# A paired plan for the first merge step, and a third seven-product block in the last three bodies

## The chip, the core and the metric

One core of a Trainium2 chip runs the whole program. The metric is device time in microseconds of one launch. The kernel is written in Bass: every engine has its own instruction list (PE is TensorE, DVE VectorE, ACT ScalarE, POOL GpSimd, SP the queue that issues most transfers), and engines meet only through semaphores that count up.

## The reference

A decoder layer over 256 tokens of width 2048, in float32. Cut to what matters here:

```python
h = rmsnorm(x, norm_g)
proj = h @ w_in                      # q, k, v, z of branches A (12 heads), B (8); f; q, z of M (4); gates gl
oa, ob = dilated_mixture(qa, ka, va), forgetting_attention(qb, kb, vb, log_f)
om = attention(qm, km, vm)           # km, vm from the memory tokens
ua = (oa * silu(za)) @ w_proj_a      # 1536 -> 2048;  ub from 1024, um from 1024
g = sigmoid(gl.reshape(B, S, 3, 2048) + b_gate)
merged = g[:, :, 0] * ua + g[:, :, 1] * ub + g[:, :, 2] * um
return x + merged @ w_out
```

## The kernel before

**Tiling.** All large products have the 256 tokens (two tiles of 128) on one side and a weight of 512 columns (a *chunk*) on the other; the contraction runs over tiles of 128 rows. A product is done in three passes, high by high, high by low and low by high part, so each weight must be split: ACT copies it to `whi` (1024 elements per partition, two tiles, at a time), DVE subtracts to get `wlo`. The splits of two tiles for one chunk are a *unit*. A chunk unit is 12 matmuls (2 rows tiles x 2 token tiles x 3 passes).

**The rings.** Raw weights land in four slots of four tiles (`raw`, 1 MB each, `RING` = 4), issued by SP. The split halves lie in four slots of one unit each, so ACT may start on unit u only once PE is through unit u-4 (`unit_used`), DVE follows ACT (`hi_done`), PE needs `hi_done` for its first pass and `lo_done` for its second. SP issues a load once DVE has split the last unit that used its slot: `FREED` holds, for each load, the count of `lo_done` that frees it. SP works in order: a load whose wait is not met holds back all later ones.

**Seven-product blocks.** Where two chunks are computed from the same tokens, two row tiles x two chunks x two token tiles are eight products; a Winograd-style *block* does them with seven. It costs sums of weights on DVE: `t13` (L1536, 1024 wide), then two 512-wide sums (L1544, L1546), all in `weight_sums`, which runs ahead of the unit's own split. A block is four units of 3, 6, 6 and 6 matmuls (21 in place of 24), whose splits are 512, 1024, 1024 and 1024 wide (7 tiles in place of 8), in place of two chunk units. Its products are folded at the end on DVE (`values_folded`, `fold_products`).

**Plans.** A `Plan` lists the order of units of a pair of chunks as a string: `0` and `1` are a chunk unit of the first and second chunk, `s` a block; `loads` is the order in which its 1 MB loads are issued. `c` is a load of four row tiles of one chunk, `s` one of two row tiles of both chunks (two transfers of 512 KB, L597 and L598), which a block uses; `b` is the same for a chunk unit of each chunk. `ends`, derived from these, is the last unit that reads each load.

**Stages.** Seven *bodies* (group 0 for A, 1 and 2 for M, 3 to 6 for A and B), then four *merges* of one 512-column chunk of `merged` each, then the output in two pairs. A body has chunks q, k, v, z, the first two in steps 0 to 15; in bodies 3 to 6 v and z are a pair by plan `VALUES`, with two blocks, in steps 16 to 35. Beside them each body does the attention of the group before it: scores at step 1 and probabilities times values at step 14 on PE, and gate outputs (`gate_output`), transposes, and norms of its own q and k on DVE at fixed step numbers (`U_...`). q and k are turned by way of DRAM: DVE transposes 32x32 blocks (L1228), SP writes four pieces (L525, 128 KB each), waits, reads back (L529); then ACT and DVE split (L948, L1342). Merges 1 to 3 (`merge`) have gates 0 and 1 as a pair with four blocks (plan `GATES`), then gate 2, then the projections of M, A and B. The first merge (`merge_first`) has no pair: gate 2, gate 0, gate 1, M, A, B, 42 chunk units in a row, since its first half still has the attention of group 6 beside it.

## Time and profile before

| | |
|---|---|
| median of 3 runs | 1153.64 us (1153.19 to 1154.48) |
| the profiled execution | 1153.32 us, span 1151.5 us, so 1.8 us lie around the span |
| busy PE / DVE / ACT / POOL | 1144.2 / 887.1 / 599.6 / 44.0 us |
| granted TensorE clock | 1.00 in all slices |
| transfers | 276.13 MB, mean 240 GB/s |

The profile is of one execution. Busy time of a pipelined engine overlaps a little with that of the next instruction; what an instruction really takes in a queue of its like is the distance between two starts, and that is what is used below.

### The profile page before, as it was taken

Reading aid. Unit: us, or ns where it says so; the run is one execution under the profiler, and the core shown is the slowest. Engines: PE = TensorE matmul, PEld = TensorE weight load, DVE = VectorE, ACT = ScalarE, POOL = GpSimd, SP = SyncE. Lnnn points to the kernel's source line nnn. Section 1 sums busy time; section 2 is a strip of 40 time slices with the busy share of each in tenths; the row PEclk is TensorE's granted clock in tenths of the full one; section 3 lists DMA queues with packets and bytes.
Section 4 is the critical chain, followed back from the end, with each engine's and each line's share of the span. In section 5 each row is a group of like instructions: output and inputs, shape, how many; then the busy total and the mean of one; then the engine's idle time right before and its main releaser. Section 6 shows DMA issues by size and latency. Waiting matters only on the chain.

```text
span 1151.5 us, 13899 instructions
## 1 busy us (share of the span) xinstructions
PE 1144.2 (99%) x5229; PEld 951.6 (83%) x5229; DVE 887.1 (77%) x1128; ACT 599.6 (52%) x743; POOL 44.0 (4%) x37
## 2 busy tenths in 40 slices
PE   8999999999999999999999999999999999999998
PEld 7788888888888888888888888888888888888887
DVE  6776588577779769778877866589769868988997
ACT  6565445445546546635645553455536545554643
POOL 1110000000010000000000000000000000000000
PEclk9999999999999999999999999999999999999999
DMA  9998789658576687687777876754865775485872
GB/s 334 311 273 322 252 271 332 215 191 292 180 259 225 241 268 236 237 263 224 260 250 256 265 260 213 222 176 157 290 208 183 249 253 181 154 286 183 276 244 101
DMA packets 148082, 276.13 MB, mean 240 GB/s; under 512 B 9837, under 2 KB 33061, under 8 KB 148016
## 3 DMA queue, kind: packets, MB, share of 16 engines
q1 hardware_dynamic: 135936, 258.31, 67.3%
q10 hardware_dynamic: 11600, 16.87, 4.9%
q8 instruction: 41, 0.67, 0.2%
q14 instruction: 25, 0.20, 0.1%
q0 software_dynamic: 480, 0.07, 0.0%
HBM read 251.34 MB, written 26.24 MB: 241 GB/s over the span
## 4 chain that ended last, share of the span: by engine, by line
PE 99%; DMA 0%; DVE 0%; issue 0%
PE acc L1856 21%; PE acc L1864 21%; PE acc L1860 21%; PE acc L2053 6%; PE acc L2051 6%; PE acc L2047 6%; PE side L2024 2%; PE side L2022 2%; PE side L2019 2%; PE acc L2022 2%; PE acc L2024 2%; PE acc L2019 2%; PE side L2051 1%; PE side L2053 1%; PE side L2047 1%; PE side L1898 1%
## 5 line engine op out<-in xcount | busy, mean ns | idle before, releaser
L1175 DVE TENSOR_TENSOR w_lo<-w_raw,w_hi 128x1024 fp32r<-128x1024 f32 x197 | 239.3, 1221 | 129.2 <-ACT w_hi L752 128.8
L752 ACT ACTIVATE w_hi<-w_raw 128x1024 fp32r<-128x1024 f32 x197 | 208.2, 1059 | 216.1 <-PE acc L1864 186.9
L1564 DVE TENSOR_TENSOR w_lo<-w_raw,w_hi 128x1024 fp32r<-128x1024 f32 x184 | 223.4, 1220 | 65.9 <-ACT w_hi L996 65.5
L996 ACT ACTIVATE w_hi<-w_raw 128x1024 fp32r<-128x1024 f32 x184 | 193.7, 1058 | 146.0 <-PE acc L1864 106.3
L1856 PE MATMUL acc<-w_hi,hT_hi 128*128 128x512 f32 x700 | 188.6, 391 | 0.0
L1860 PE MATMUL acc<-w_lo,hT_hi 128*128 128x512 f32 x700 | 187.2, 389 | 0.0
L1864 PE MATMUL acc<-w_hi,hT_lo 128*128 128x512 f32 x700 | 187.1, 389 | 0.0
L1860 PEld LDWEIGHTS acc<-w_lo,hT_hi 128*128 128x128 f32 x700 | 131.4, 188 | 27.5
L1864 PEld LDWEIGHTS acc<-w_hi,hT_lo 128*128 128x128 f32 x700 | 131.4, 188 | 27.4
L1856 PEld LDWEIGHTS acc<-w_hi,hT_hi 128*128 128x128 f32 x700 | 130.2, 188 | 27.0 <-issue 0.9
L996 ACT ACTIVATE w_hi<-group 128x1024 fp32r<-128x1024 f32 x52 | 55.3, 1063 | 74.5 <-PE acc L2053 60.2
L2047 PE MATMUL acc<-w_hi,hT_hi 128*128 128x512 f32 x264 | 73.5, 389 | 0.0
L2051 PE MATMUL acc<-w_lo,hT_hi 128*128 128x512 f32 x264 | 73.5, 389 | 0.0
L2053 PE MATMUL acc<-w_hi,hT_lo 128*128 128x512 f32 x264 | 73.5, 389 | 0.0
L1564 DVE TENSOR_TENSOR w_lo<-group,w_hi 128x1024 fp32r<-128x1024 f32 x52 | 62.9, 1220 | 11.9 <-ACT w_hi L996 11.9
L1856 PE MATMUL acc<-w_hi,ozT_hi 128*128 128x512 f32 x224 | 59.9, 389 | 0.0
L1864 PE MATMUL acc<-w_hi,ozT_lo 128*128 128x512 f32 x224 | 59.9, 389 | 0.0
L1860 PE MATMUL acc<-w_lo,ozT_hi 128*128 128x512 f32 x224 | 59.9, 389 | 0.0
L2053 PEld LDWEIGHTS acc<-w_hi,hT_lo 128*128 128x128 f32 x264 | 49.5, 188 | 10.3
L2051 PEld LDWEIGHTS acc<-w_lo,hT_hi 128*128 128x128 f32 x264 | 49.6, 188 | 10.3
L2047 PEld LDWEIGHTS acc<-w_hi,hT_hi 128*128 128x128 f32 x264 | 49.5, 188 | 10.2
L1860 PEld LDWEIGHTS acc<-w_lo,ozT_hi 128*128 128x128 f32 x224 | 42.0, 188 | 8.7
(286 smaller groups left out, 1525.2 us busy)
## 6 DMA issues: line engine op xcount, KB each, us to landing
w_raw<-in_w_in_dram SPq DMA_DIRECT2D x122, 1024.0 KB, 6.1
w_raw<-in_w_in_dram SPq DMA_DIRECT2D x43, 512.0 KB, 4.9
w_raw<-in_w_mem_kv_dram SPq DMA_DIRECT2D x16, 1024.0 KB, 6.0
w_raw<-in_w_proj_a_dram SPq DMA_DIRECT2D x12, 1024.0 KB, 7.4
w_raw<-in_w_proj_m_dram SPq DMA_DIRECT2D x8, 1024.0 KB, 8.4
w_raw<-in_w_proj_b_dram SPq DMA_DIRECT2D x8, 1024.0 KB, 5.1
w_raw<-in_w_out_dram SPq DMA_DIRECT2D x16, 512.0 KB, 5.0
w_raw<-in_w_out_dram SPq DMA_DIRECT2D x8, 1024.0 KB, 6.6
```

The source lines that it names most:

```text
L752: act.activation(whi[:, ring(u0, s)], raw[:, slot, UK * (s % 2):UK * (s % 2) + UK], ACT.Copy)\
L996: act.activation(whi[:, at], source, ACT.Copy).then_inc(hi_done, 1)
L1175: dve.tensor_tensor(wlo[:, ring(u0, s)], raw[:, (l0 + s // 2) % RING, UK * (s % 2):UK * (s % 2) + UK], whi[:, ring(u0, s)].bitcast(F32), A ...
L1564: dve.tensor_tensor(wlo[:, at], source, whi[:, at].bitcast(F32), ALU.subtract).then_inc(lo_done, 1)
L1856: pe.matmul(banks[t][:], x_pair[0][:, k + j, toks[t]], whi[:, at, j], start=first and j == 0, stop=False)
L1860: pe.matmul(banks[t][:], x_pair[0][:, k + j, toks[t]], wlo[:, at, j], start=False, stop=False)
L1864: o = pe.matmul(banks[t][:], x_pair[1][:, k + j, toks[t]], whi[:, at, j], start=False, stop=last and j == UK - 1)
L2019: pe.matmul(bank[:], a[0], whi[:, slot, i], start=names[i] in plan.starts(s), stop=False)
L2022: pe.matmul(bank[:], a[0], wlo[:, slot, i], start=False, stop=False)
L2047: pe.matmul(banks[t][:], x_pair[0][:, k + j, toks[t]], whi[:, slot, j], start=j == 0 and names[t] in plan.starts(s), stop=False)
L2051: pe.matmul(banks[t][:], x_pair[0][:, k + j, toks[t]], wlo[:, slot, j], start=False, stop=False)
L2053: o = pe.matmul(banks[t][:], x_pair[1][:, k + j, toks[t]], whi[:, slot, j], start=False, stop=j == UK - 1 and last)
```

## The change

It has three parts.

1. The **first merge** is reordered: gate 2 (8 units), the projection of M (4 units), then gates 0 and 1 as a pair by the new plan `FIRST_GATES` with three blocks (22 units), then A (6) and B (4). That is 44 units in place of 42. Its folds, sums and gate tanhs are those of `merge`, at their own places; PE waits for the last gate output (`oz_done`) at unit 5 of the pair (step 17, the first unit of its first block), since blocks write the banks that the attention of group 6 used. The oz turn (attention output by way of DRAM) moves from loads 13 and 14 to load 12, both halves, and its split from steps 26 and 27 to 32 and 33.
2. **Bodies 4, 5 and 6** get plan `THREE` with three blocks in place of two: 38 steps in place of 36. Beside it the turn of k (step 23) moves to 25, the q scale (22) to 24, the q split (24) to 27 on ACT and 37 on DVE, the k split (33) to 35 on ACT and 37 on DVE, the oz split (26, 27) to 30 and 33 on ACT and 35 and 36 on DVE, the folding of values (34, 35) to 36 and 37, the oz turn to load 12. Body 3 keeps two blocks.
3. The constants become a `Steps` record per body; nothing else of them changes.

```diff
-VALUES = Plan("000000s11s1111", (("c", 0, 4), ("c", 0, 8), ("c", 0, 12), ("s", 0, 0), ("c", 1, 4), ("s", 0, 2), ("c", 1, 8),
-                                 ("c", 1, 12)), 0, 7, ())
+TWO = Plan("000000s11s1111", (("c", 0, 4), ("c", 0, 8), ("c", 0, 12), ("s", 0, 0), ("c", 1, 4), ("s", 0, 2), ("c", 1, 8),
+                              ("c", 1, 12)), 0, 7, ())
+THREE = Plan("0000s10s1s111", (("c", 0, 8), ("b", 0, 6), ("s", 0, 0), ("c", 0, 12), ("s", 0, 2), ("c", 1, 8), ("s", 0, 4),
+                               ("c", 1, 12)), 0, 5, ())
...
+ORDINARY = Steps()
+WITH_TWO = Steps(TWO, (34, 35), k_split=(33, 33), bias=33)
+IN_MERGE = Steps(oz_split=((32, 33), (32, 33)), oz_loads=(12, 12))
+WITH_THREE = Steps(THREE, (36, 37), 24, (15, 25), (27, 37), (35, 37), ((30, 33), (35, 36)), 37, (12, 12))
+FIRST_GATES = Plan("00000s1s1s111", (("c", 0, 8), ("b", 0, 6), ("c", 0, 12), ("s", 0, 0), ("s", 0, 2), ("c", 1, 8), ("s", 0, 4),
+                                     ("c", 1, 12)), sum(PROJ_K[1:]) // UK, 5, (20, 21, 21, 23, 24, 25, 26))
+MERGE_HEAD = CU + PROJ_K[0] // UK
...
     def areas(n):
...
+        if n == 0:
+            return halves(0), halves(1024), (part(0, 512), part(512, 512))
...
             def oz_turn(a, i):
 
-                if i == L_OZT:
+                write, read = STEPS[a + 1].oz_loads
+                if i == write:
                     sp.wait_ge(oz_turned, a + 1)
                     spread(turn_dram[2], oz_squares, oz_out)
-                if i == L_OZT + 1:
+                if i == read:
...
-                    elif n == 1:
+                    elif n == 0:
                         dve.wait_ge(scores_done, 2 * GROUPS)
+                        dve.wait_ge(pv_done, 2 * GROUPS)
...
+            def merge_first(attn):
+                chunk_free(c0)
+                for s in range(CU):
+                    attention(*attn, s)
+                    unit(m0, s, hT, UK * s, acc[0], s == 0, s == CU - 1)
+                projection(m0, CU, c0 + 1, 0, LAST_M + 1)
+                chunk_free(CHUNK[0])
+                for s, (kind, at, k, ld) in enumerate(FIRST_GATES.units):
+                    attention(*attn, MERGE_HEAD + s)
+                    if s == FIRST_GATES.second:
+                        chunk_free(CHUNK[0] + 1)
+                        pe.wait_ge(oz_done, 2 * GROUPS)
+                    if kind == "s":
+                        block_unit(0, s, at, k)
+                    else:
+                        chunk_unit(0, s, at, k)
+                projection(START[0], FIRST_GATES.len, c0 + 4, 1, M_GROUPS + A_GROUPS)
+                projection(START[0], FIRST_GATES.len + PROJ_K[1] // UK, c0 + 5, 2, GROUPS)
```

**DVE, the end of the pair of body 6.** From the split of the landed k (`mT_lo<-group,mT_hi 128x1024`) to the first four splits of the merge (L1175, after: L1226). L1564 and L1615 are splits of the pair; L1571 to L1583 and L1622 to L1634 fold the two chunks. Before:

```order
L1342 TENSOR_TENSOR mT_lo<-group,mT_hi 128x1024 [waits mk_hi]
L1564 TENSOR_TENSOR w_lo<-w_raw,w_hi 128x1024 [waits hi_done]
L1571 TENSOR_TENSOR group<-side1,group 128x512 [waits first_copied]
L1573 TENSOR_TENSOR group<-side3,group 128x512 [waits value_sum]
L1575 SCALAR_TENSOR_TENSOR group<-acc00,rsx,group 128x512 [waits first_copied]
L1564 TENSOR_TENSOR w_lo<-w_raw,w_hi 128x1024 [waits hi_done]
L1579 TENSOR_TENSOR group<-side2,group 128x512 [waits oz_lo]
L1581 TENSOR_TENSOR group<-side2,group 128x512 [waits value_sum]
L1583 SCALAR_TENSOR_TENSOR group<-acc01,rsx,group 128x512 [waits second_copied]
L1175 TENSOR_TENSOR w_lo<-w_raw,w_hi 128x1024 [waits hi_done] x4
```

After, from the first oz split (`ozT_lo`):

```order
L1370 TENSOR_TENSOR ozT_lo<-group,ozT_hi 128x4x128 [waits oz_hi]
L1615 TENSOR_TENSOR w_lo<-w_raw,w_hi 128x1024 [waits hi_done]
L1622 TENSOR_TENSOR group<-side1,group 128x512 [waits first_copied]
L1624 TENSOR_TENSOR group<-side3,group 128x512 [waits value_sum]
L1626 SCALAR_TENSOR_TENSOR group<-acc00,rsx,group 128x512 [waits first_copied]
L1370 TENSOR_TENSOR ozT_lo<-group,ozT_hi 128x4x128 [waits oz_hi]
L1615 TENSOR_TENSOR w_lo<-w_raw,w_hi 128x1024 [waits hi_done]
L1630 TENSOR_TENSOR group<-side2,group 128x512 [waits oz_lo]
L1632 TENSOR_TENSOR group<-side2,group 128x512 [waits value_sum]
L1634 SCALAR_TENSOR_TENSOR group<-acc01,rsx,group 128x512 [waits second_copied]
L1392 TENSOR_TENSOR mT_lo<-group,mT_hi 128x512 [waits mq_hi]
L1392 TENSOR_TENSOR mT_lo<-group,mT_hi 128x1024 [waits mk_hi]
L1226 TENSOR_TENSOR w_lo<-w_raw,w_hi 128x1024 [waits hi_done] x4
```

The splits of oz, which stood ahead of the last block's splits, now stand among the folds, and the splits of q and k stand behind them, right before the first split of the next stage.

**SP, the first merge around the oz turn.** L525 and L561 spread the transposed attention output into `turned_oz`, L529 and L565 read it back; the other rows are weight loads. Before:

```order
L472 DMA w_raw<-in_w_in_dram 128x4x512 [waits lo_done] x2
L472 DMA w_raw<-in_w_proj_m_dram 128x4x512 [waits lo_done] x2
L525 DMA turned_oz<-group 32x4x256 [waits oz_turned]
L525 DMA turned_oz<-group 32x4x256 x3
L472 DMA w_raw<-in_w_proj_a_dram 128x4x512 [waits lo_done]
L529 DMA group<-turned_oz 128x1024 [waits oz_out]
L472 DMA w_raw<-in_w_proj_a_dram 128x4x512 [waits lo_done] x2
```

After:

```order
L634 DMA w_raw<-in_w_in_dram 128x2x512 [waits lo_done]
L635 DMA w_raw<-in_w_in_dram 128x2x512
L508 DMA w_raw<-in_w_in_dram 128x4x512 [waits lo_done]
L634 DMA w_raw<-in_w_in_dram 128x2x512 [waits lo_done]
L635 DMA w_raw<-in_w_in_dram 128x2x512
L561 DMA turned_oz<-group 32x4x256 [waits oz_turned]
L561 DMA turned_oz<-group 32x4x256 x3
L565 DMA group<-turned_oz 128x1024 [waits oz_out]
L508 DMA w_raw<-in_w_in_dram 128x4x512 [waits lo_done]
L508 DMA w_raw<-in_w_proj_a_dram 128x4x512 [waits lo_done] x3
```

The load of four tiles of chunk 1 (the first L508; pair load 5), the two halves of the third block's load (the L634 and L635 behind it; pair load 6) and the four pieces of `turned_oz` stand in a row. Load 5 waits for the last split that used its slot, that of unit 9 of the pair (step 21); load 6 waits for one that is earlier (unit 4).

**DVE, the first merge behind the attention of group 6.** Before, from the last gate outputs (L1304) on; L1693 are products of a gate, L1313 the turn of oz:

```order
L1304 SCALAR_TENSOR_TENSOR group<-side1,rden,group 128x128 [waits chunk_taken,z_gated,rden_done,pv_done]
L1304 SCALAR_TENSOR_TENSOR group<-side1,rden,group 128x128 x3
L1693 SCALAR_TENSOR_TENSOR group<-acc10,rsx,group 128x512 [waits z_gated,gb_in,scores_done,unit_used]
L1175 TENSOR_TENSOR w_lo<-w_raw,w_hi 128x1024 [waits hi_done]
L1313 STREAM_TRANSPOSE group<-group 128x8x4x32 [waits oz_out,oz_done]
L1693 SCALAR_TENSOR_TENSOR group<-acc11,rsx,group 128x512 [waits z_gated,gb_in,scores_done,unit_used]
L1175 TENSOR_TENSOR w_lo<-w_raw,w_hi 128x1024 [waits hi_done] x7
```

After, from the sums of the second block (its `t13`, L1587) to the split of unit 14 of the pair (the last row, step 26):

```order
L1587 TENSOR_TENSOR group<-w_raw 128x1024 [waits lo_done,pair_in2,load_in2]
L1615 TENSOR_TENSOR w_lo<-w_raw,w_hi 128x1024 [waits hi_done]
L1595 TENSOR_TENSOR group<-w_raw,group 128x512 [waits t13_done]
L1597 TENSOR_TENSOR group<-w_raw,group 128x512 [waits t2_done]
L1609 TENSOR_TENSOR w_lo<-w_raw,w_hi 128x512 [waits hi_done]
L1615 TENSOR_TENSOR w_lo<-w_raw,w_hi 128x1024 [waits hi_done]
L1615 TENSOR_TENSOR w_lo<-group,w_hi 128x1024 [waits hi_done] x2
L1587 TENSOR_TENSOR group<-w_raw 128x1024 [waits lo_done,pair_in0,load_in0]
L1615 TENSOR_TENSOR w_lo<-w_raw,w_hi 128x1024 [waits hi_done]
```

Seven splits in a row, which wait for ACT alone, became splits with sums between them, and `t13` of the third block, which waits for both halves of pair load 6, stands ahead of the split of unit 14.

## Rows read from the trace of the kernel before

**Rows 1.** The page, part 1: busy time, share of the span and instructions.

```profile
PE 1144.2 (99%) x5229; PEld 951.6 (83%) x5229; DVE 887.1 (77%) x1128; ACT 599.6 (52%) x743; POOL 44.0 (4%) x37
```

**Rows 2.** Waits of PE: engine, line, waited for, us, times, longest.

```profile
PE acc L1953 <- DMA cst<-in_consts_dram: 3.9, 1, 3.9
```

**Rows 3.** Timeline of PE, merge 1: start, us, engine, line, operation, out<-in, sizes, count.

```profile
865.84 0.39 PE L2019 MATMUL side<-w_hi,hT_hi 128*128 128x512 f32 x1
...
870.60 1.07 PE L2047 MATMUL acc<-w_hi,hT_hi 128*128 128x512 f32 x4
...
873.32 0.39 PE L2019 MATMUL side<-w_hi,hT_hi 128*128 128x512 f32 x1
```

**Rows 4.** Windows, pair of body 5: PE, PEld, DVE, ACT, POOL busy; clock; DMA share; GB/s.

```profile
521.00:563.00 42.00, 42.00 (x187) 34.79 (x186) 39.48 (x46) 26.09 (x30) 2.54 (x1) 1.00 0.77 257
```

**Rows 5.** Timeline of DVE, the second block of body 5.

```profile
541.68 1.22 DVE L1536 TENSOR_TENSOR group<-w_raw 128x1024 f32<-128x1024 f32 x1
542.82 1.22 DVE L1564 TENSOR_TENSOR w_lo<-w_raw,w_hi 128x1024 fp32r<-128x1024 f32 x1
...
544.55 0.69 DVE L1544 TENSOR_TENSOR group<-w_raw,group 128x512 f32<-128x512 f32 x1
545.28 0.69 DVE L1546 TENSOR_TENSOR group<-w_raw,group 128x512 f32<-128x512 f32 x1
545.88 0.69 DVE L1558 TENSOR_TENSOR w_lo<-w_raw,w_hi 128x512 fp32r<-128x512 f32 x1
546.49 1.22 DVE L1564 TENSOR_TENSOR w_lo<-w_raw,w_hi 128x1024 fp32r<-128x1024 f32 x1
```

**Rows 6.** Timeline of PE and of ACT, body 5: one turn of the ring.

```profile
547.66 0.39 PE L2019 MATMUL side<-w_hi,hT_hi 128*128 128x512 f32 x1
...
547.91 1.06 ACT L996 ACTIVATE w_hi<-group 128x1024 fp32r<-128x1024 f32 x1 [1.66 <-PE acc L2053]
```

**Rows 7.** Timeline of DVE, then of PE, from body 5's folds to body 6.

```profile
554.69 0.69 DVE L1571 TENSOR_TENSOR group<-side,group 128x512 f32<-128x512 f32 x1
...
556.68 1.22 DVE L1564 TENSOR_TENSOR w_lo<-w_raw,w_hi 128x1024 fp32r<-128x1024 f32 x1
...
559.66 3.50 DVE L1175 TENSOR_TENSOR w_lo<-w_raw,w_hi 128x1024 fp32r<-128x1024 f32 x3
...
564.21 1.07 PE L1860 MATMUL acc<-w_lo,hT_hi 128*128 128x512 f32 x4
```

**Rows 8.** Lines view of L472, windows 895:896 and 995:997, two loads each, issued 0.4 us apart.

```profile
DMA to landing us min/median/max: 6.1/7.2/8.3
...
DMA to landing us min/median/max: 4.9/6.1/7.2
```

**Rows 9.** Body 5's k: its transpose on DVE; its reading back, issued at 544.68.

```profile
534.51 1.24 DVE L1228 STREAM_TRANSPOSE group<-group 128x1024 f32<-128x1024 f32 x1
...
DMA to landing us min/median/max: 3.5/3.5/3.5
```

**Rows 10.** Timeline of PE, then of DVE, first merge, after probabilities times values.

```profile
697.10 1.17 PE L1856 MATMUL acc<-w_hi,hT_hi 128*128 128x512 f32 x4
...
702.41 1.12 DVE L1304 SCALAR_TENSOR_TENSOR group<-side,rden,group 128x128 f32<-128x128 f32 x4
703.44 0.74 DVE L1693 SCALAR_TENSOR_TENSOR group<-acc,rsx,group 128x512 f32<-128x512 f32 x1
704.10 1.22 DVE L1175 TENSOR_TENSOR w_lo<-w_raw,w_hi 128x1024 fp32r<-128x1024 f32 x1
```

**Rows 11.** Windows, the end of the launch: columns as in rows 4.

```profile
1148.00:1151.00 3.00, 0.08 (x1) 0.00 (x0) 0.69 (x1) 0.00 (x0) 0.00 (x0) 1.00 0.46 175
1151.00:1152.00 1.00, 0.00 (x0) 0.00 (x0) 0.00 (x0) 0.00 (x0) 0.00 (x0) 0.85 0.00 0
```

**Rows 12.** Timeline of PE, the start of the launch: two runs of 128-column matmuls.

```profile
6.04 2.13 PE L1953 MATMUL acc<-cst 128*128 128x128 f32 x9
...
11.53 1.04 PE L1946 MATMUL side<-cst,group 128*128 128x128 f32 x8
```

More of the change, by code:

```diff
@@ L176 @@
 VALUES_S = 2 * CU
-PAIRED_U = VALUES_S + VALUES.len
-PLANS = {g - GROUPS: VALUES for g in range(FIRST_PAIRED, GROUPS)}
-PLANS.update({n: GATES for n in range(1, NCH)})
+STEPS = [ORDINARY] * FIRST_PAIRED + [WITH_TWO] + [WITH_THREE] * (GROUPS - FIRST_PAIRED - 1) + [IN_MERGE]
+PLANS = {g - GROUPS: STEPS[g].plan for g in range(FIRST_PAIRED, GROUPS)}
+PLANS.update({n: GATES if n else FIRST_GATES for n in range(NCH)})
 PLANS[FIRST_OUT], PLANS[FIRST_OUT + 1] = OUT_A, OUT_B
@@ L190 @@
     START[g - GROUPS], LOAD0[g - GROUPS] = at + VALUES_S, len(FREED)
-    FREED += [at + VALUES_S + end + 1 for end in VALUES.ends]
-    at += PAIRED_U
+    FREED += [at + VALUES_S + end + 1 for end in STEPS[g].plan.ends]
+    at += STEPS[g].len
 BODY_AT.append(at)
-START[0], LOAD0[0] = at, len(FREED)
-FREED += [at + 2 * i + 2 for i in range(MERGE_U // 2)]
-at += MERGE_U
-for n in range(1, FIRST_OUT + 2):
+MERGE_LOAD0 = len(FREED)
+FREED += [at + 2 * i + 2 for i in range(MERGE_HEAD // 2)]
+at += MERGE_HEAD
+for n in range(FIRST_OUT + 2):
     START[n], LOAD0[n] = at, len(FREED)
@@ L214, in paired, with oz_split_at @@
     return isinstance(g, int) and g >= FIRST_PAIRED
+def oz_split_at(kind, a):
+    later = 2 if kind == "m" else 0
+    return [tuple(s + later for s in at) for at in STEPS[a + 1].oz_split]
 def pairs_before(g):
@@ L666, in pair_loads, with merge_first, beside @@
                     turn(i)
+            def merge_first():
+                def beside(i):
+                    prob_turn("last", GROUPS - 1, i)
+                    oz_turn(GROUPS - 1, i)
+                head = [(w_in_v[:, :, G0 + 2 * D:], k) for k in range(0, KT, LK)]
+                head += [(w_pm, k) for k in range(0, PROJ_K[0], LK)]
+                for i, (w, k) in enumerate(head):
+                    sp.wait_ge(lo_done, load_freed(MERGE_LOAD0 + i - RING))
+                    load(w, 0, k, (MERGE_LOAD0 + i) % RING)
+                    beside(i)
+                rest = [(w_pa, k) for k in range(0, PROJ_K[1], LK)] + [(w_pb, k) for k in range(0, PROJ_K[2], LK)]
+                pair_loads(0, rest, [gate_pair[:, :, i] for i in range(2)], 0, lambda i: beside(len(head) + i))
             def merge(n):
@@ L1011, in body @@
                 u0 = BODY_AT[g]
-                for s in range(PAIRED_U if paired(g) else BODY_U):
+                for s in range(STEPS[g].len):
                     if attn is None and 0 < s < CU:
@@ L1604, in body @@
                 u0 = BODY_AT[g]
-                for s in range(PAIRED_U if paired(g) else BODY_U):
+                for s in range(STEPS[g].len):
                     if attn is None and 0 < s < CU:
@@ L2076, in body @@
                 u0 = BODY_AT[g]
-                for s in range(PAIRED_U if paired(g) else BODY_U):
+                for s in range(STEPS[g].len):
                     w = s // CU
```

203 lines of the change are left out of this document (108 added, 95 removed).

## The prediction

> **What bounds the kernel now.** I read the page first: TensorE is busy for 1144.2 of 1151.5 us, VectorE for 887.1 [rows 1]. The waits of TensorE hold one entry, 3.9 us for the constants at the start [rows 2]; the reader is to see that no wait for a weight, a split or an attention result stands there. So a matmul that goes away is time, and a wait of any length that appears on TensorE is time too. Then the timeline of a stage that has blocks already: from the first matmul of a block to that of the chunk unit behind it 4.76 us (21 matmuls), from there to the next block 2.72 us (12 matmuls) [rows 3], 0.2267 us each. Last, VectorE where the change adds to it: in the pair of body 5 it is busy for 39.48 of 42 us [rows 4]. The mean of 77% hides that; what an added block is worth is read here.
>
> **The gain.** The orders of TensorE show two units more per changed stage (44 for 42, 38 for 36), and each block stands for two chunk units: 21 matmuls in place of 24. Three blocks in the first merge and one more in each of three bodies are six, 18 matmuls, 18 x 0.2267 = 4.08 us. This is all the change can give, and it is certain.
>
> **What a block costs elsewhere.** On VectorE, by distances between starts [rows 5]: t13 1.14, the two sums 0.73 and 0.60, the split of 512 columns 0.61, and 1.135 for each split of 1024. Three wide splits and one narrow with the sums are 6.49 us against 2 x 1.135 for the two units replaced: 4.2 us more on an engine that had 2.5 us left in that pair. The window has two blocks, so the third does not fit into its idle time; the rest must come out of the lead that VectorE has on TensorE at the end.
>
> **The end of bodies 4, 5 and 6.** I count from T, the first matmul of the second block of the new plan (step 26). ScalarE starts a unit's high part 0.25 us after TensorE leaves the ring slot, and takes 1.06 [rows 6]; the split of step 29 so starts at T + 1.36. From there VectorE has a queue without a gap, as the order shows: 8 wide splits 9.08, one narrow 0.61, t13 1.14, sums 1.33, two oz splits 1.20 (each like a sum of 512), the folds 1.99 and 1.85 (554.69 to 556.68, and 559.66 less 556.68 less a split of 1.13) [rows 7], the q and k splits 0.60 + 1.13. That is 18.9 us, to T + 20.3; the first split of the next stage ends at T + 21.5. TensorE has from T on a block, a unit, a block, three units and a high pass: 4.76 + 2.72 + 4.76 + 8.16 + 0.91 = 21.3. So it waits 0.2 us. In the body before, the first three splits start at 559.66, the first ends 1.2 us later, and its matmul comes at 564.21 [rows 7]: 3.3 us of lead, which the block (4.2 - 0.68) eats. The folds themselves hide behind nothing any more: each tenth that is late there is late on TensorE.
>
> Two transfers bear on the same place. The load of the unit behind the third block waits for the split of step 24, and the two halves of that block's weights stand behind it in SP's list. By the same count VectorE ends that split 6.5 us ahead of T. Of two such loads issued 0.4 us apart the first landed after 6.1 and 4.9 us, the second after 8.3 and 7.2 [rows 8]: the weights are there at T + 1.1 to T + 2.2, with another stream beside them perhaps at T + 2.8, and VectorE's t13 asks for them at T + 2.5: 0 to 0.3 us late. And k: its transpose ran at 534.5 to 535.7, it was read back from 544.7 on and was there 3.5 us later [rows 9], 12.5 us behind the transpose. In the new order the transpose, at step 25, ends at T - 3.1 by VectorE's count, so k is there at T + 9.4, and ScalarE comes to its split behind the high part of step 35 at T + 9.5 to 9.7. It has about 0.3 us to spare, and VectorE another 0.3 on ScalarE's next high part; beyond that a late k moves VectorE's whole queue. SP has 1 MB more ahead of it in this stretch, 4 us if it had the 257 GB/s [rows 4] for itself, of which most lies beside the rest. I bound it by 0 and 2 us late, which is 0 to 1.4 on TensorE. For both together I take 0.5 us a body, nearer to the lower end, since the k of the trace waits for its turn in SP's list rather than for bandwidth. A body then costs 0.7 and three cost 2.1 (0.6 to 5.7).
>
> **The first merge.** I count from M, TensorE's first matmul after probabilities times values (697.10 before) [rows 10]. Behind it TensorE has three chunk units (8.16, and 0.1 for the first), the first block, a unit, the second block: unit 14 of the pair starts at M + 20.5, and its low pass at M + 21.4. VectorE waits at M for the attention's last product (the banks of the sums), and then has t13, a split, a gate product (0.66), sums, a narrow split, two gate outputs (702.41 to 703.44, 1.03 each) with a split between [rows 10]: 8.1 us to the last gate output, for which TensorE waits at M + 8.3. That just holds. On to the split of unit 9: a split, the oz transpose (1.16, from its 1.24 long row in a queue [rows 9]), a split, t13, a split: M + 13.8. Only now SP may issue pair load 5 and, behind it, load 6, which has been free for long. Its second half is the last of 2 MB, and the four oz pieces follow at once: by rows 8 it lands 7.2 to 8.3 us after its own issue, 0.4 behind that of load 5, and up to 0.6 later for the pieces: M + 21.4 to M + 23.1. VectorE's t13 for the third block waits for it, ahead of the split of unit 14 (the order's last rows). So this split ends another 1.14 + 1.22 later: M + 23.8 to M + 25.5, against M + 21.4. **TensorE stands still for 2.4 to 4.1 us; I take 3.6**, since here it is three transfers, not two, that share with the pieces. Only if load 6 landed within 5.3 us of its issue would there be no wait; the fastest second transfer of rows 8 took 7.6 with its start. Behind this place TensorE has the block and three units whose splits are caught up, so the loss stays single. Below nothing the merge can't cost: no wait was there that could go.
>
> **Sum.** -4.08 + 2.1 + 3.6 = +1.6 us, on the profiled execution's 1153.3; the median lies 0.3 above that, so 1155.3 us.
>
> **Rivals.**
> *The cover holds* (faster). Each load lands like the first of its pair, in 4.9 us [rows 8], k is in time: left are three waits of 0.2. 1153.6 - 4.1 + 0.6 = 1150.2. Against it: the order of the queue is SP's list, and only the first of each pair was that fast. Chance 0.12.
> *The clock falls with the wait in the merge* (slower). In the trace the clock was granted at its full level, 2.4 GHz, in every slice; at the end it still stood at 1.00 through 2.9 us in which TensorE was idle, and was on its way down in the next one [rows 11]. At the start nine 128-column matmuls took 1.92 us, 0.213 each, where later eight took 0.8, 0.1 each [rows 12]: half speed, 1.2 GHz, for some 4 us after idleness. If the wait reaches 3.6 to 4, TensorE comes back at half speed and loses some 2 us more: 1157.4. For it: the length; against it: 2.9 us did nothing. Chance 0.20. The Trainium skill ("TensorE: Matmul & The Clock Gate", Why this matters for your kernels) warns of idle gaps between bursts of matmuls, after which the clock is back at its low level; by that rule this rival would be the forecast, 1157.4.
> *The bodies cost their upper end* (slower). k comes 2 us late each time, and the block's weights 0.3: 1.9 a body, 5.7 in place of 2.1, 1158.9. It decides as soon as k needs more than 13.1 us from transpose to landing. Chance 0.18, of which 0.05 still ends within 0.2%.
> *The forecast as worked out*: 0.50; its own spread (merge 2.4 to 4.1, bodies 0.6 to 4) is 1152.5 to 1157.6, so about 0.10 of it lies over +2.3 us.
>
> **The numbers.** A measurement of this kernel can tell about 0.2%, 2.3 us. Faster by more: only the first rival, 0.12. Slower by more: 0.20 + 0.13 + 0.10 = 0.43. The rest, 0.45, is within 0.2%. The range reaches to 1151.2 below (the merge's wait nearly gone) and to 1159.2 above, leaving 0.2 out.
>
> **What the profile after would show.** Right: 21 matmuls a block at 0.2267; in TensorE's waits an entry for a low pass of a chunk unit of the pair (released by VectorE's low part) with 3 to 4 us in the first merge, and before it VectorE idle, released by a DMA into the raw weights at t13; at each body's first or second unit an idle time of 0.2 to 1. The clock at 1.00 through the first merge decides the second rival; a gap ended by the transposed k, the third. Wrong: no wait in the merge (then load 6 landed early, and the change is faster), or one that ends on the high part or on the last gate output, for which VectorE's sum to M + 8.1 would be short.

## The result, and the profile after

| | before | after |
|---|---|---|
| median, 11 runs each | 1153.84 us | 1157.05 us (1155.62 to 1160.23) |
| ratio, with its 95% interval | | 1.0029 (1.0021 to 1.0037) |
| the profiled execution | 1153.32 us, span 1151.5 | 1155.91 us, span 1154.1 |

The changed kernel is slower by 0.29%. Its runs lie further apart than those of before, and each run lists a mean granted clock of TensorE, which sorts most of them: at or below 1155.91 us there are four runs, all at 1.000; the five with less (0.999 to 0.997) are at 1157.13 to 1160.23. Two runs between them, 1156.94 and the median itself, 1157.05, also stand at 1.000, so the clock does not explain those two. The start of the launch can be part of it: in the kept profiles the 706th matmul, for which no kernel here differs, begins at 151.4 to 152.9 us. The profiled execution is one of the four, so it shows the change without what the clock adds. What the clock adds is shown further down, in an experiment whose profile caught it.

A mean of 0.999 alone does not say that the clock fell at a wait. Two profiled executions further down (the bodies alone, and the swap) list 0.999, and their windows show the low level only at the end of the launch, behind the last matmul. For the bodies alone:

```profile
160.00:1149.00 989.00, 987.23 (x4481) 820.71 (x4479) 786.40 (x956) 513.32 (x616) 24.34 (x11) 1.00 0.69 232
1149.00:1152.00 3.00, 0.00 (x0) 0.00 (x0) 0.44 (x1) 0.00 (x0) 0.00 (x0) 0.80 0.45 171
```

So of the five runs here the three at 0.998 and 0.997 surely fell, and the two at 0.999 (1157.37 and 1158.29) may have. The columns are those of [rows 4]; the counts of runs under 1.000 below are to be read in the same way.

Busy times on the page of the changed kernel, against [rows 1]:

```profile
PE 1141.7 (99%) x5211; PEld 947.5 (82%) x5211; DVE 914.8 (79%) x1166; ACT 608.1 (53%) x756; POOL 42.5 (4%) x37
```

There are 18 matmuls fewer, as forecast, and 27.7 us more of VectorE. The share of TensorE says 99% in both; it is rounded, and a part of what was work is now waiting. Its waits, against the single entry of [rows 2] (us in total, times, longest):

```profile
PE acc L2010 <- DMA cst<-in_consts_dram: 4.0, 1, 4.0
PE side L2108 <- DVE w_lo L1615: 2.8, 1, 2.8
PE acc L1917 <- DVE w_lo L1226: 1.9, 3, 1.3
PE side L2076 <- issue: 0.2, 1, 0.2
```

L2108 is the low pass of a chunk unit of a pair, L1917 that of a unit of a body or of the merge's head. Two timelines of TensorE show the first merge's wait and, of the three behind the bodies, the second:

```profile
719.45 0.39 PE L2104 MATMUL side<-w_hi,hT_hi 128*128 128x512 f32 x1
719.67 0.39 PE L2104 MATMUL acc<-w_hi,hT_hi 128*128 128x512 f32 x1
722.90 0.50 PE L2108 MATMUL side<-w_lo,hT_hi 128*128 128x512 f32 x1 [2.84 <-DVE w_lo L1615]
```

```profile
563.39 1.07 PE L1913 MATMUL acc<-w_hi,hT_hi 128*128 128x512 f32 x4
564.76 0.50 PE L1917 MATMUL acc<-w_lo,hT_hi 128*128 128x512 f32 x1 [0.30 <-DVE w_lo L1226]
```

I take a wait or an idle time as the distance of two starts less the usual 0.227 us. In the merge that is 722.90 - 719.67 - 0.23 = 3.00, and 0.11 more because the first matmul behind a wait takes longer (its 0.50 for 0.39). Done for every place behind the first 160 us, against the same sum in the trace of before:

| term | forecast | profile |
|---|---|---|
| 18 matmuls | -4.1 | -4.1 |
| behind bodies 4, 5, 6 | +2.1 (0.7 each) | +2.7 (1.58, 0.57, 0.58) |
| wait at pair unit 14 of the first merge | +3.6 | +3.1 |
| small gaps of the first merge (five, the longest 0.3) | 0 | +0.7 |
| sum | +1.6 | +2.4 |

The profiled execution is 1155.91 - 1153.32 = 2.6 us longer than that of before, so the table accounts for it to 0.2.

The chain that set the merge's wait stands on three engines. The split of step 21 (unit 9) ended at 712.07; SP issued pair load 5 then, load 6 behind it. The second half of load 6 (line view of its issue):

```profile
L635 SPq DMA_DIRECT2D w_raw<-in_w_in_dram x1: 469/469/469, 713.1 to 713.1; - x1
...
DMA to landing us min/median/max: 7.3/7.3/7.3
```

VectorE (timeline), idle from the end of the second block's splits until that landing, at 720.4:

```profile
715.06 2.35 DVE L1615 TENSOR_TENSOR w_lo<-group,w_hi 128x1024 fp32r<-128x1024 f32 x2
720.48 1.22 DVE L1587 TENSOR_TENSOR group<-w_raw 128x1024 f32<-128x1024 f32 x1 [3.07 <-DMA w_raw<-in_w_in_dram]
721.62 1.22 DVE L1615 TENSOR_TENSOR w_lo<-w_raw,w_hi 128x1024 fp32r<-128x1024 f32 x1
```

The `t13` of the third block waits for the load, and the split that TensorE needs stands behind it and ends at 722.84; the low pass starts at 722.90.

### The profile page after: what moved, and what is told of

Read it like the earlier page. It is cut to its first block, busy times and chain, and to the rows that moved or that the text cites. A ratio compares the mean times of both kernels' runs of the same rounds, so it can differ in the third digit from the quotient of the medians.

```text
span 1154.1 us, 13954 instructions
## 1 busy us (share of the span) xinstructions
PE 1141.7 (99%) x5211; PEld 947.5 (82%) x5211; DVE 914.8 (79%) x1166; ACT 608.1 (53%) x756; POOL 42.5 (4%) x37
## 4 chain that ended last, share of the span: by engine, by line
PE 91%; DVE 6%; DMA 2%; issue 0%; ACT 0%; SPq 0%; DVEq 0%; ACTq 0%
PE acc L1917 19%; PE acc L1921 19%; PE acc L1913 19%; PE acc L2110 5%; PE acc L2108 5%; PE acc L2104 5%; DVE w_lo L1615 3%; PE side L2081 2%; PE side L2079 2%; PE side L2076 2%; PE acc L2079 1%; PE acc L2081 1%; PE acc L2076 1%; PE side L2108 1%; PE side L2110 1%; PE side L2104 1%
## 5 line engine op out<-in xcount | busy, mean ns | idle before, releaser
L1615 DVE TENSOR_TENSOR w_lo<-w_raw,w_hi 128x1024 fp32r<-128x1024 f32 x204 | 247.5, 1218 | 71.0 <-ACT w_hi L1038 70.8
L1226 DVE TENSOR_TENSOR w_lo<-w_raw,w_hi 128x1024 fp32r<-128x1024 f32 x171 | 206.9, 1219 | 93.1 <-ACT w_hi L795 92.7
L1917 PE MATMUL acc<-w_lo,hT_hi 128*128 128x512 f32 x636 | 170.5, 390 | 1.9 <-DVE w_lo L1226 1.9
L1913 PE MATMUL acc<-w_hi,hT_hi 128*128 128x512 f32 x636 | 171.4, 391 | 0.0
L1921 PE MATMUL acc<-w_hi,hT_lo 128*128 128x512 f32 x636 | 170.1, 389 | 0.0
L1917 PEld LDWEIGHTS acc<-w_lo,hT_hi 128*128 128x128 f32 x636 | 119.2, 188 | 27.9 <-DVE w_lo L1226 3.2
L1921 PEld LDWEIGHTS acc<-w_hi,hT_lo 128*128 128x128 f32 x636 | 119.4, 188 | 24.9
L1913 PEld LDWEIGHTS acc<-w_hi,hT_hi 128*128 128x128 f32 x636 | 118.2, 188 | 24.6 <-issue 0.9
L1038 ACT ACTIVATE w_hi<-group 128x1024 fp32r<-128x1024 f32 x64 | 68.0, 1062 | 86.2 <-PE acc L2110 70.4
L1615 DVE TENSOR_TENSOR w_lo<-group,w_hi 128x1024 fp32r<-128x1024 f32 x64 | 77.0, 1218 | 11.4 <-ACT w_hi L1038 11.4
L2104 PE MATMUL acc<-w_hi,hT_hi 128*128 128x512 f32 x270 | 76.4, 389 | 0.0
L2108 PE MATMUL acc<-w_lo,hT_hi 128*128 128x512 f32 x270 | 76.3, 389 | 0.0
L2110 PE MATMUL acc<-w_hi,hT_lo 128*128 128x512 f32 x270 | 76.3, 389 | 0.0
L1917 PE MATMUL acc<-w_lo,ozT_hi 128*128 128x512 f32 x224 | 59.9, 389 | 0.0
L2110 PEld LDWEIGHTS acc<-w_hi,hT_lo 128*128 128x128 f32 x270 | 50.7, 188 | 10.5
L2108 PEld LDWEIGHTS acc<-w_lo,hT_hi 128*128 128x128 f32 x270 | 50.7, 188 | 10.4
L2104 PEld LDWEIGHTS acc<-w_hi,hT_hi 128*128 128x128 f32 x270 | 50.6, 188 | 10.4
L1913 PEld LDWEIGHTS acc<-w_hi,ozT_hi 128*128 128x128 f32 x224 | 42.0, 188 | 8.7
```

The source lines that it names most:

```text
L1038: act.activation(whi[:, at], source, ACT.Copy).then_inc(hi_done, 1)
L1226: dve.tensor_tensor(wlo[:, ring(u0, s)], raw[:, (l0 + s // 2) % RING, UK * (s % 2):UK * (s % 2) + UK], whi[:, ring(u0, s)].bitcast(F32), A ...
L1615: dve.tensor_tensor(wlo[:, at], source, whi[:, at].bitcast(F32), ALU.subtract).then_inc(lo_done, 1)
L1913: pe.matmul(banks[t][:], x_pair[0][:, k + j, toks[t]], whi[:, at, j], start=first and j == 0, stop=False)
L1917: pe.matmul(banks[t][:], x_pair[0][:, k + j, toks[t]], wlo[:, at, j], start=False, stop=False)
L1921: o = pe.matmul(banks[t][:], x_pair[1][:, k + j, toks[t]], whi[:, at, j], start=False, stop=last and j == UK - 1)
```

## The experiments

**One half of the change at a time.** First the merge alone:

```diff
-STEPS = [ORDINARY] * FIRST_PAIRED + [WITH_TWO] + [WITH_THREE] * (GROUPS - FIRST_PAIRED - 1) + [IN_MERGE]
+STEPS = [ORDINARY] * FIRST_PAIRED + [WITH_TWO] * (GROUPS - FIRST_PAIRED) + [IN_MERGE]
```

> The first merge of the changed kernel alone; bodies 3 to 6 all keep two blocks. My theory (TensorE's matmuls plus its waits): 9 matmuls fewer are -2.04 us; the merge's waits of the changed kernel stay, 3.0 us at the low pass of pair unit 14 and some 0.8 in small gaps, so an undisturbed execution is at +1.7 us over before, 1155.4. If it is this wait that lets the clock fall in part of the executions, the runs scatter upward as those of the changed kernel do (to 1160), with a granted clock of 0.997 to 0.999 in the longer ones, and the median is about 1156.5. Rival (the merge waits because VectorE comes late out of body 6): the wait shrinks by the 1.4 us by which VectorE is earlier here, and the result is at 1154 or less.

Measured: 1157.57 us median of 7 (1155.70 to 1158.68); the kernel before, timed beside these experiments, 1153.77; ratio 1.0033 (1.0021 to 1.0044). The one run at clock 1.000 took 1155.70, as the theory had it (1155.4); six of seven had less, and were 1.5 us or more above it. The wait was 3.3 us, not shorter, so VectorE's lateness out of body 6 is not its cause: the rival falls. This profile is of a run with less clock (1158.41 us), and shows what that is. Windows (columns as in [rows 4]):

```profile
719.00:722.50 3.50, 0.43 (x2) 0.01 (x1) 2.35 (x3) 2.33 (x3) 0.00 (x0) 0.89 0.57 183
722.50:724.00 1.50, 1.44 (x3) 1.16 (x4) 1.47 (x4) 0.20 (x1) 0.00 (x0) 0.50 0.90 257
724.00:726.00 2.00, 2.00 (x6) 1.60 (x5) 2.00 (x3) 0.00 (x0) 0.00 (x0) 0.50 1.02 385
726.00:728.00 2.00, 2.00 (x6) 1.52 (x6) 1.19 (x2) 1.34 (x2) 0.00 (x0) 0.50 1.05 405
728.00:730.00 2.00, 2.00 (x9) 1.62 (x8) 1.93 (x2) 1.20 (x2) 0.00 (x0) 0.87 0.88 327
```

And its timeline of TensorE:

```profile
722.56 0.79 PE L2108 MATMUL side<-w_lo,hT_hi 128*128 128x512 f32 x1 [3.13 <-DVE w_lo L1615]
723.15 0.63 PE L2108 MATMUL acc<-w_lo,hT_hi 128*128 128x512 f32 x1
723.58 0.63 PE L2108 MATMUL side<-w_lo,hT_hi 128*128 128x512 f32 x1
...
727.85 0.63 PE L2076 MATMUL side<-w_hi,mT_hi 128*128 128x512 f32 x1
728.27 0.52 PE L2079 MATMUL acc<-w_lo,hT_hi 128*128 128x512 f32 x1
728.63 0.40 PE L2079 MATMUL side<-w_lo,mT_hi 128*128 128x512 f32 x1
```

Within the wait the granted clock goes from 1.00 to 0.50 (1.2 GHz); the matmuls behind it start 0.427 us apart in place of 0.227, until 728.3, when it is back. That costs 2.8 us, nearly as much as the wait itself.

The bodies alone: `WITH_THREE` for bodies 4 to 6 in the kernel before, its first merge untouched.

```diff
-PLANS = {g - GROUPS: VALUES for g in range(FIRST_PAIRED, GROUPS)}
+STEPS = [ORDINARY] * FIRST_PAIRED + [WITH_TWO] + [WITH_THREE] * (GROUPS - FIRST_PAIRED - 1) + [ORDINARY]
+PLANS = {g - GROUPS: STEPS[g].plan for g in range(FIRST_PAIRED, GROUPS)}
```

> Three blocks in bodies 4, 5 and 6 alone; the first merge is that of before. My theory: -2.04 us of matmuls, and waits of 1.5, 0.5 and 0.5 us at the first low pass behind the bodies with 0.1 each for the restart: +0.7 us, 1154.5, all runs within 1 us of each other and a granted clock of 1.000 in all, since no wait is as long as the merge's. Rival (any wait of TensorE can let the clock fall, the 1.5 us one too): the runs scatter as those of the changed kernel. Rival (the waits of the bodies are paid only since they come before the new merge): faster than before, 1151.8.

Measured: 1154.15 us (1153.46 to 1155.35, 11 runs); ratio 1.0004 (0.9995 to 1.0013), no difference that can be told. The waits were 0.9, 0.5 and 0.5 us, so the stage's gain of 2.04 is given back: -2.0 + 2.3. A clock under 1.000 shows in one run of 11, the profiled one, and there it fell only behind the last matmul. So the slowdown is the merge's; the bodies' blocks bring and cost nothing that can be told.

**Is the load late, or the memory slow?** The changed kernel, where SP issues load 6 of the first merge ahead of load 5. Slots and waits stay; only the order differs.

```diff
             def pair_loads(n, rest, views, c, turn):
                 plan = PLANS[n]
-                for i in range(len(plan.ends)):
+                order = list(range(len(plan.ends)))
+                if n == 0:
+                    order[5:7] = [6, 5]
+                for at, i in enumerate(order):
...
-                    turn(i)
+                    turn(at)
```

> The changed kernel, with two loads of the first merge issued in the other order: pair load 6 (weights of the third block) ahead of pair load 5, whose slot comes free late. Theory (the third block's weights are late only because they stand behind load 5 in SP's list): load 6 lands some 8 us earlier than it is asked for, the 3.0 us wait is gone and with it the scatter of the runs: 1155.9 - 3.1 = 1152.8, clock 1.000. Rival (it is a matter of bandwidth: load 6 early pushes load 5 and the pieces back): a wait of 1 us or more at the high pass of unit 14, 1154 to 1155.

Measured: 1153.76 us (1152.70 to 1154.29, 11 runs); ratio 0.9999 (0.9990 to 1.0008). Its waits of TensorE:

```profile
PE acc L2013 <- DMA cst<-in_consts_dram: 4.0, 1, 4.0
PE acc L1920 <- DVE w_lo L1229: 2.0, 3, 1.4
PE side L2006 <- DMA group<-in_x_dram: 0.3, 1, 0.3
PE side L2079 <- issue: 0.2, 1, 0.2
```

The merge's entry is gone and so is the scatter. Load 6 was issued at 701.1 and was complete at 706.5, long ahead of its reader; load 5 landed 5.8 us after its issue. So the place in SP's list is what can be changed to take the wait away: a load whose slot had been free since step 16 stood behind one whose slot came free at step 21. The transfer was slower there too (7.3 us for the second half of load 6, against 5.0 when load 6 goes by itself), so what it shares with its neighbours is a part of the wait. I expected 1152.8, and the profiled execution took 1153.95. Of the 1.1 us missing about 0.5 lies at the start of the launch (the wait for `in_x_dram` above, which the edit does not touch, and what follows it), 0.5 is in new small gaps of the merge (the longest 0.23, at the low pass of unit 14), and 0.1 behind the bodies. The small gaps of the changed kernel, 0.7, were in the 1155.9 that I started from, and stay.

**And the bodies' queue.** With that swap, in the three bodies the low splits of q and k go behind the first split of the next stage.

```diff
             def split_late(g, s):
+                if STEPS[g] is WITH_THREE:
+                    if s == STEPS[g].len:
+                        dve.wait_ge(mq_hi, g + 1)
+                        low(late_q, part(512, 512)).then_inc(mq_lo, 1)
+                        dve.wait_ge(mk_hi, g + 1)
+                        low(late_k, part(1024, 1024)).then_inc(mk_lo, 1)
+                    return
...
                     else:
                         lo(u0, s)
+                    if s == 0 and g and STEPS[g - 1] is WITH_THREE:
+                        split_late(g - 1, STEPS[g - 1].len)
```

> The changed kernel with the swap, and in the three bodies the low splits of q and k on VectorE put behind the first split of the next stage in place of ahead of it. Theory (VectorE's queue of T + 18.9 us is what is late at the end of a body): 1.73 us leave the path, which covers the waits of 1.5, 0.5 and 0.5 us: no wait there, 1152.8 - 2.7 = 1150.1. Rival (a late k transfer sets the end of the body): the wait of 1.5 us behind body 4 stays, 1151.6. Rival (the scores of the next body come too early for k now): a new wait at step 1, up to 1 us a body.

Measured: **1150.70 us** (1150.12 to 1151.17, 8 runs), before 1153.77; ratio 0.9974 (0.9964 to 0.9985). This version beats both kernels. Its waits of TensorE:

```profile
PE acc L2024 <- DMA cst<-in_consts_dram: 3.9, 1, 3.9
PE side L2090 <- issue: 0.2, 1, 0.2
```

No wait behind a body is left, that of body 4 included, and the scores of the next body found their k. The matmuls saved, -4.1, and the small gaps that are left, +1.2, give 1150.9.

The late splits without the swap:

> The changed kernel with the late low splits of q and k, without the swap of loads. Theory (the two costs are separate): the three waits behind the bodies go, as in the run with both, and the merge's wait stays at 3.0 to 3.3 us and goes on drawing the clock down in some executions: undisturbed executions at 1155.7 - 3.0 = 1152.8, the others up to 4 us above, median 1153.5 to 1154.5. Rival (the merge's wait came from VectorE's lateness out of the bodies): it shrinks as well, 1151.

Measured: 1155.04 us (1154.04 to 1158.93, 11 runs). The merge's wait was 3.3 us, and nine of 11 runs had less clock. The two runs at 1.000 took 1154.04 and 1154.25, a little over a microsecond more than the 1152.8 expected. Some of the nine, such as 1154.37 at 0.999, lie too close to these two for a fall at the wait; four are at 0.998 or less. The profile is one of those, and there the fall came 1.5 us after TensorE had resumed at 721.70:

```profile
718.00:721.70 3.70, 0.54 (x4) 0.12 (x2) 2.41 (x3) 2.39 (x3) 0.00 (x0) 1.00 0.55 194
721.70:723.20 1.50, 1.50 (x7) 1.24 (x8) 1.47 (x3) 0.13 (x1) 0.00 (x0) 1.00 0.92 276
723.20:726.60 3.40, 3.40 (x10) 2.62 (x9) 3.40 (x4) 2.07 (x2) 0.00 (x0) 0.50 1.03 393
```

The two costs are separate: taking away the bodies' one leaves the merge's as it was.

**What does an idle TensorE cost by itself?** The kernel before with one wait added and nothing else: TensorE waits in merge 2, ahead of pair unit 5, for power operations of GpSimd that begin when it ends unit 4.

```diff
+            pool.wait_ge(unit_used, START[2] + 5)
+            for i, n in enumerate(HOLD):
+                if i:
+                    pool.wait_ge(held, i)
+                pool.tensor_tensor(rs[:, 0:n], ms[:, 0:n], half[:, 0:n], ALU.pow).then_inc(held, 1)
...
+                    if n == 2 and s == 5:
+                        pe.wait_ge(held, len(HOLD))
```

> The kernel before, with one added wait: in merge 2, ahead of pair unit 5, TensorE waits for one power operation of GpSimd on 128x8, which starts when TensorE ends unit 4; it took 2.54 us elsewhere. Nothing else changes, so this measures the price of an idle TensorE by itself. Theory (a wait of up to about 2.9 us leaves the clock alone): +2.8 us, 1156.6, granted clock 1.00 behind it, runs within 1 us. Rival (any idle of this kind lets the clock fall): matmuls of 0.427 us behind it, and 2 to 4 us more.

> The same with two power operations, 128x8 and 128x2, one after the other: 3.5 to 4.3 us of idle. Theory: the clock falls in part of the executions or in all, behind the wait; time +4 us where it doesn't, +7 where it does, 1157.7 to 1161. Rival (the merge's lower clock had another cause than the idle): +4 us in all executions, clock 1.00.

> The same with two power operations on 128x8: some 5.3 us of idle. Theory: the clock falls in every execution, since the wait is longer than any seen with a clock of 1.00; +5.3 for the wait and 3 us or more for matmuls at half speed: 1162 or above, granted clock about 0.997 in all. Rival: +5.3 alone, 1159.

| hold | idle in the profile | median | over before (1153.62) | runs under 1.000 |
|---|---|---|---|---|
| short | 2.45 us | 1156.57 | +3.0 | 1 of 9 |
| middle | 3.97 us | 1159.35 | +5.7 | 4 of 4 |
| long | 4.91 us | 1160.80 | +7.2 | 4 of 4 |

The short hold costs its own length and a little; the two longer ones some 2 us on top. Windows of the middle one:

```profile
870.70:874.60 3.90, 0.10 (x1) 0.00 (x0) 3.87 (x6) 1.06 (x1) 3.60 (x2) 1.00 0.63 207
874.60:876.00 1.40, 1.39 (x3) 1.14 (x4) 0.53 (x1) 0.00 (x0) 0.00 (x0) 0.52 1.00 278
876.00:878.00 2.00, 2.00 (x6) 1.57 (x5) 0.00 (x0) 0.00 (x0) 0.00 (x0) 0.50 1.02 368
878.00:880.00 2.00, 2.00 (x10) 1.64 (x10) 0.00 (x0) 0.72 (x1) 0.00 (x0) 0.98 0.22 83
```

and of the short one:

```profile
871.30:873.60 2.30, 0.06 (x1) 0.00 (x0) 2.27 (x5) 1.06 (x1) 2.15 (x1) 1.00 0.39 77
873.60:875.00 1.40, 1.35 (x6) 1.14 (x7) 1.40 (x2) 0.00 (x0) 0.00 (x0) 1.00 1.04 396
```

In the middle one the clock is at half behind the wait until about 878, with six matmuls in those 2 us against ten in the next 2. So an idle TensorE is enough for the clock to fall; no late load and no queue of VectorE behind it is needed.

**Do the oz pieces slow the load?** The changed kernel with the spread one load later.

```diff
-IN_MERGE = Steps(oz_split=((32, 33), (32, 33)), oz_loads=(12, 12))
+IN_MERGE = Steps(oz_split=((32, 33), (32, 33)), oz_loads=(13, 13))
```

> The changed kernel with the spread of oz one load later (behind pair load 7 in place of behind load 6), so that its four pieces are not in flight with loads 5 and 6. The second half of load 6 took 7.3 us to land there. Theory (the pieces take some of its bandwidth): it lands 0.3 to 0.6 us sooner, the merge's wait is 2.4 to 2.7 us in place of 3.0, and more of the executions keep the clock: median 1155.6. Rival (the pieces are behind it and take nothing): same landing within 0.2 us, same wait, 1157.

Measured: 1157.75 us (1157.34 to 1158.48, 4 runs), all four under 1.000. The second half of load 6 took 6.9 us (line view of its issue), and the wait was 2.6 us in place of 3.0:

```profile
DMA to landing us min/median/max: 6.9/6.9/6.9
```

In the four profiles with the pieces right behind it the same half took 7.3, 7.6, 7.6 and 7.4. But the edit does not take the transfers behind load 6 away: SP now issues pair load 7, 1 MB, at 714.0, and the pieces from 714.9 on, where the first piece went out at 713.6. So the order behind load 6 is worth 0.4 to 0.7 us of its landing, in one profile; what the pieces take by themselves is not shown. The time did not follow, since the clock fell all the same: in the profile some 1.3 us after TensorE had resumed, behind 2.6 us of idle. I had expected a wait of this length to leave it alone more often.

**Order on VectorE.** The changed kernel, with the split of unit 14 ahead of the `t13` that waits for the load.

```diff
-                        weight_sums(0, at)
-                        lo_pair(0, at)
+                        if at == FIRST_GATES.at[2] - 1:
+                            lo_pair(0, at)
+                            weight_sums(0, at)
+                        else:
+                            weight_sums(0, at)
+                            lo_pair(0, at)
```

> The changed kernel with one exchange on VectorE: in the first merge the split of pair unit 14 stands ahead of the t13 sum of the third block, which waits for load 6. Theory (the split of unit 14 is late only because it is queued behind a sum that waits for a transfer): its low pass has no wait; the third block itself then waits, since its t13, sums and first split still come 4 us behind the landing of load 6: 1.5 to 2 us at its second or third matmul in place of 3.0 to 3.3. A wait that short leaves the clock alone: 1155.9 - 1.2 = 1154.7 with all runs within 1.5 us. Rival (VectorE only shifts the same sum): the wait stays at 3 us one place later, and the runs scatter to 1160.

Measured: 1156.77 us (1155.99 to 1158.30, 7 runs). The wait moved to the third block and was 2.0 us, as the theory had it; but all seven runs were under 1.000 (six at 0.999, the profiled one among them), and the lowest is 1.3 us above the 1154.7 expected. Timeline of TensorE:

```profile
721.81 0.39 PE L2080 MATMUL side<-w_hi,hT_hi 128*128 128x512 f32 x1
724.05 0.50 PE L2083 MATMUL side<-w_lo,hT_hi 128*128 128x512 f32 x1 [1.85 <-DVE w_lo L1609]
724.38 0.40 PE L2085 MATMUL side<-w_hi,hT_lo 128*128 128x512 f32 x1
...
725.77 0.63 PE L2083 MATMUL side<-w_lo,mT_hi 128*128 128x512 f32 x1
```

Full speed for 1.0 us behind the wait, then half. So 2.0 us of idle here did what 2.45 did not do in the profiled execution in merge 2, nor in seven other runs there. The length of a wait doesn't decide alone, and my expectation of this run and of the one before was wrong in that.

**Place or neighbours?** The short hold again, in the kernel before ahead of step 23 of the first merge, and in the fastest version ahead of pair unit 14.

```diff
+            pool.wait_ge(unit_used, START[0] + 23)
+            pool.tensor_tensor(rs[:], ms[:], half[:], ALU.pow).then_inc(held, 1)
...
+                    if s == 23:
+                        pe.wait_ge(held, 1)
```

> The kernel before, with the short hold (one power operation of GpSimd on 128x8) moved from merge 2 to the first merge: ahead of step 23, some 24 us behind the attention of group 6, at about the time at which the changed kernel waits. In merge 2 this hold made 2.45 us of idle and left the clock alone in 8 of 9 executions; in the changed kernel 2.0 to 3.3 us of idle in the first merge let it fall in most. Theory A (the place in the program matters: the first merge, close behind the attention): the clock falls here too in most executions, +2.5 for the wait and 1.5 us or more on top, 1157.7 or above. Theory B (what stands right before the wait matters, blocks and stalls in the changed kernel, a plain run of chunk units here): clock 1.00, +2.8, 1156.5.

Measured: 1156.10 us (1155.14 to 1157.40, 10 runs), before 1153.53; six of ten under 1.000, three of them at 0.998 (1156.86 to 1157.40) and three at 0.999 (1156.04 to 1156.14, below the 1156.56 of a run at 1.000). The idle time in the profile was 1.93 us. Windows:

```profile
721.40:723.30 1.90, 0.16 (x1) 0.00 (x0) 0.55 (x1) 1.58 (x2) 1.64 (x1) 1.00 0.35 88
723.30:724.40 1.10, 1.06 (x4) 0.86 (x5) 1.10 (x2) 0.00 (x0) 0.00 (x0) 0.94 0.98 374
724.40:727.40 3.00, 3.00 (x8) 2.31 (x7) 0.17 (x1) 0.00 (x0) 0.00 (x0) 0.50 0.44 169
```

> The fastest kernel so far (changed kernel with the swap and the late splits, 1150.7) with the short hold ahead of pair unit 14 of the first merge, the place of the changed kernel's wait, behind its second block. Theory A and theory B both expect the clock to fall here in most executions: 1150.7 + 2.5 + 1.5 or more, 1154.7 or above, and clocks under 1.000. Rival (only the length matters, and 2.45 us is too short): 1153.4 with clocks of 1.000.

Measured: 1155.22 us (1152.78 to 1156.84, 10 runs), eight of ten under 1.000, all eight at least 1.6 us above the other two; the idle time in the profile was 2.83 us, and that execution, 1152.78, is one of the two that kept the clock.

A plain run of chunk units stands ahead of the hold in the kernel before, and still the clock fell in the profile, and in three to six runs of ten. So blocks and earlier stalls are not needed, and theory B is out. Theory A, that the place counts, fits the counts (one of nine in merge 2) but is not shown. Its 1157.7 or more did not come. The same GpSimd operation took 2.15, 1.64 and 2.53 us in the three profiles, so the idle time of the runs that were not profiled is unknown. And the hold in merge 2 ran on another chip than these two, so the chip is a rival that no run here excludes.

Chance is the nearest rival, and the end of the launch supports it, since TensorE does the same there in every kernel. In the swap's profile the last matmul ends at 1148.70:

```profile
1148.31 0.39 PE L1896 MATMUL acc<-w_hi,mT_lo 128*128 128x512 f32 x1
```

```profile
1149.00:1152.00 3.00, 0.00 (x0) 0.00 (x0) 0.43 (x1) 0.00 (x0) 0.00 (x0) 0.79 0.45 171
```

A mean of 0.79 over 3 us, with levels of 1.00 and 0.50 alone, puts the fall at 1150.7, 2.0 us after that end. In the kernel before [rows 11] it came at 1151.7, 3.6 us after the end at 1148.08. The same idle time so lowered the clock in one execution and not yet in the other. What sets the moment stays open.

## Why the prediction was right or wrong

**What bounds the kernel, the gain.** Right: 18 matmuls at 0.2267 us.

**The bodies.** The count held where it could be counted. In body 5, T is 542.99; the first split of the next stage ended at 564.71, T + 21.7 (forecast 21.5), and the wait was 0.46 us. For body 6 it was the same. k landed about 12.3 us behind its transpose there (12.5 forecast). In body 4 it took 14.1 us, past the 13.1 at which the third rival was to begin, and ScalarE (timeline) waited for it:

```profile
462.33 1.06 ACT L991 ACTIVATE mT_hi<-group 128x1024 fp32r<-128x1024 f32 x1 [1.28 <-DMA group<-turned_k]
```

There the wait was 1.47 us. The two go together over the kernels that have this queue: ScalarE's wait for k in body 4 was 0.73, 0.87, 1.28, 1.36 and 1.74 us, and TensorE's behind the body 0.92, 1.07, 1.47, 1.56 and 1.85 (bodies alone, split first, changed kernel, swap, oz later). So 2.7 in place of 2.1: the term was a little small, and one third of that rival came true, in the one body of three.

**The merge.** The mechanism was the one forecast, engine by engine: load 6 behind load 5 in SP's list, `t13` waiting for it, the split of unit 14 behind `t13`, TensorE at the low pass. VectorE's side was forecast well: with M = 697.72 in the changed kernel, 3.6 us of wait means that the split of unit 14 ends at M + 25.0, and it ended at M + 25.1. TensorE's side was not. I had counted nothing for small gaps (0.7 in all), among them 0.3 at the first block, where I had written that the last gate output "just holds"; they brought TensorE to the low pass at M + 22.2 in place of M + 21.4. So the wait was 3.0 (0.1 more for the restart), and the gaps are not a loss beside it but a part of the same delay: 3.8 together, against 3.6. Within VectorE's side two errors cancel: SP issued the second half of load 6 1.0 us after load 5, where I had 0.4 between two issues, and the split of unit 9 was 0.5 late, but the landing took 7.3 us, at the lower end of 7.2 to 8.9.

**The sum.** +1.6 forecast, +2.4 by the profile, +2.6 between the two profiled executions: 1155.3 against 1155.62 to 1155.91 for four of the six runs at 1.000. The medians moved by 3.2 us, twice the forecast's 1.6, and 0.29% is past the 0.2% that I gave 0.45; it lies in "slower by more", 0.43. The median is inside the range, but the forecast as worked out gives the undisturbed runs and not the median.

**The step that was off** is the chance of the second rival. I gave 0.20 to "the clock falls with the wait in the merge", and set against it that 2.9 us of idle at the end of the launch did nothing [rows 11]. It came in three to five of the 11 runs. Without those five the median would be 1155.85; with them it is 1157.05, close to the 1157.4 worked out for this rival. That closeness is partly luck: the median falls between runs that kept the clock and runs that did not, and belongs itself to the former. The price, 2 us, was about right (2.8 in the one that was profiled, some 2 behind the longer holds). The mistake was to read one row at one place as what an idle time of that length does everywhere. The same place in the swap's profile has the fall 2.0 us after the last matmul, and in the first merge it came behind 1.93 us of idle, while 2.45 us in merge 2 left the clock alone in eight of nine runs. What I should have asked was in what share of executions it falls; the single profile before could not say that, and the range rightly reached past it. The Trainium skill ("TensorE: Matmul & The Clock Gate", Why this matters for your kernels) warns of idle gaps between matmul bursts, and by that rule this rival was the forecast; the traces agree for the holds of 4 and 4.9 us, and show the fall at shorter ones too, while the changed kernel's own profile kept the clock through 3.0 us.

**The first rival** (the cover holds) did not come. The swap of two loads took the merge's wait away (1153.76), and with the late splits of q and k as well the time was 1150.70, near the 1150.2 given for it.

## What to carry to other kernels

An order that saves work on the bound engine has to be read on the queues too: a load that is free to go, behind one that is not, becomes a wait of the bound engine by way of a sum that stands ahead of a split. Look for the operation that waits for a transfer while the next one in the queue is needed and ready, and for what the bound engine does not need before its next pass. A wait of a microsecond costs a microsecond; one of 2 to 4 us on TensorE can cost 1.5 to 3 more, and only several runs with their granted clocks tell how often.
